# Filler products on TensorE at six places of a two-block transformer kernel, and the last expert's output finished by column halves

### Which function is being tuned?

```python
def reference(x, ...):                       # x: (1, 256, 1024) float32
    x = first_block(x, ...)
    return second_block(x, ...)

def first_block(x, ...):
    for l in range(2):
        h = _rmsnorm(x, norm_mix[l])
        ...                                  # four mixers of h, gated and summed into merged
        x = x + merged @ w_out[l]
        h = _rmsnorm(x, norm_ffn[l])
        if l % 2 == 0:
            x = x + _swiglu(h, ffn_w1[l // 2], ffn_w3[l // 2], ffn_w2[l // 2])
        else:                                # 8 experts of width 1408, the best 2 of each token
            x = x + _moe_ffn(h, router[l // 2], moe_w1[l // 2], moe_w3[l // 2], moe_w2[l // 2])
    return x

def recurrent_block(h, norm_g, w_in, conv_w, conv_b, gate_w, gate_b, lam, w_out):
    u = rmsnorm(h, norm_g)
    z = u @ w_in
    y = jax.nn.gelu(z[..., :LRU_WIDTH])
    xr = causal_conv(z[..., LRU_WIDTH:], conv_w, conv_b)
    hr = rg_lru(xr, gate_w, gate_b, lam)     # gates, then a scan over the tokens
    return (y * hr) @ w_out

def second_block(x, ...):
    h = x
    for layer in range(2):
        if layer < 1:
            h = h + recurrent_block(h, ...)
        else:
            ...                              # shared keys and values, attention
        h = h + swiglu(h, f_norm[layer], f_w_in[layer], f_w_out[layer])
    return h
```

### Which lines change?

It has four parts.

- TensorE gets products whose results nobody reads: `keep_busy(b, n)` writes n products of constants, 256 columns wide, to bank b. There are 5 narrow ones (128 columns of x by the identity) ahead of the first layer's first column products, 2, 3 and 3 wide ones in the routing, 6 behind the last expert's scatter, and 3 in the recurrence ahead of its output products.
- The last expert's output products run over both column halves for seven of the eleven slabs, and then finish the left half before the right one. ScalarE and VectorE scale and split each half by itself, and TensorE scatters and VectorE adds by halves too.
- ScalarE's and VectorE's instructions of the norm behind the experts stand inside both arms of the branch; TensorE's stay behind it.
- The one-element square root that precedes norms 0 and 4 on ScalarE is no longer waited for.

```diff
--- before.py
+++ after.py
@@ -627,6 +627,8 @@
         moe_silu, moe_glu = sem("moe_silu"), sem("moe_glu")
         moe_turned, moe_hidden_hi, moe_hidden_lo = sem("moe_turned"), sem("moe_hidden_hi"), sem("moe_hidden_lo")
         moe_result_hi, moe_result_lo = sem("moe_result_hi"), sem("moe_result_lo")
+        last_half = sem("last_half")
+        HALVES = FT - 4
         moe_scattered, moe_added = sem("moe_scattered"), sem("moe_added")
         RT_A = Steps(sem("router_scalar"), "exp")
         ain_out = sem("ain_out")
@@ -882,7 +884,7 @@
                 if n == 0:
                     act.wait_ge(glu_done, 1)
                 if n in (0, 4):
-                    run(f(small[:, 15:16], small[:, 13:14], ACT.Sqrt))
+                    f(small[:, 15:16], small[:, 13:14], ACT.Sqrt)
                 if n in (2, 6):
                     split(first)
                 square(n, 0, 0)
@@ -1126,6 +1128,7 @@
                         f(glu[:, t % 2, :], banks[:, 4 + t % 4, 0:T], ACT.Silu).then_inc(glu_silu, 1)
                 act.sem_inc(unit_hi, NE * PART_UNITS - 3)
                 split(units.at("lru_in"))
+                norm_after_ffn(4, "a_norm", units.at("lru_in"))
 
             def moe_split(g):
 
@@ -1175,6 +1178,17 @@
                 f(glu[:, s % 2, 0:n], banks[:, s % 2, 0:n], ACT.Silu).then_inc(moe_silu, 1)
 
             def moe_result(e):
+                if e == NE - 1:
+                    act.wait_ge(moe_slot_gate, NE)
+                    act.wait_ge(moe_scattered, 2 * e)
+                    for c in range(2):
+                        if c:
+                            act.wait_ge(unit_used, units.at("moe", MOE_UNITS * NE))
+                        else:
+                            act.wait_ge(last_half, 1)
+                        f(result_parts[0][:, 512 * c:512 * c + 512], bank(4 + c), ACT.Copy,
+                          scale=small[:, 176 + e % 2:177 + e % 2]).then_inc(moe_result_hi, 1)
+                    return
                 act.wait_ge(unit_used, units.at("moe", MOE_UNITS * (e + 1)))
                 act.wait_ge(moe_slot_gate, e + 1)
                 if e:
@@ -1379,7 +1394,6 @@
                         experts_short()
                     with act.Else():
                         experts_crowded()
-            norm_after_ffn(4, "a_norm", units.at("lru_in"))
             lru()
             norm_after_project(5, "f_norm0", units.at("f0"))
             ffn_split("f0")
@@ -1400,6 +1414,11 @@
                 mm(out_, lhsT[0], rhs[1], False, False)
                 return mm(out_, lhsT[1], rhs[0], False, stop)
 
+            def keep_busy(b, count):
+
+                for _ in range(count):
+                    mm(bank(b)[:, 0:256], const("ones"), consts[:, CONSTS["levels"][0]:CONSTS["levels"][0] + 256])
+
             INPUT = (h_hi, h_lo)
             LOWER = (hb_hi, hb_lo)
             RESULT = (m_hi, m_lo)
@@ -1452,6 +1471,10 @@
             def two_tiles(g, out_, src=INPUT, norm=None):
 
                 split_ready(g)
+                if norm == 0:
+                    pe.wait_ge(input_lo, input_part(0, 0, 0))
+                    for _ in range(5):
+                        mm(norm_tile(0, 0, 0)[:, 0:P], const("ident"), x[:, 0, 0:P])
                 for j in range(2):
                     ins = feature_tile(out_[:, j * T:j * T + T], g, j * P, src, None if j else norm)
                 return ins
@@ -1851,6 +1874,8 @@
                                  raw_rows(g, 4)[:, k % 4, :], k == 0, k == KT - 1)
                     return ins
 
+                pe.wait_ge(ag_out, KT)
+                keep_busy(4, 3)
                 pe.wait_ge(LR_V.sem, LR_V.at("done0"))
                 for a in range(TT):
                     for c in range(2):
@@ -2014,15 +2039,25 @@
                              a == 0, a == TT - 1)
                 ins.then_inc(moe_sel_turned, 1)
 
+            def last_scatter():
+                e = NE - 1
+                pe.wait_ge(moe_added, 2 * e)
+                for c in range(2):
+                    pe.wait_ge(moe_result_lo, NE + c)
+                    for r in range(TT):
+                        for i in range(2):
+                            ins = mm(bank((6, 2)[r] + c), sel_turned[:, e % 2, r * P:r * P + P],
+                                     result_parts[i][:, 512 * c:512 * c + 512], i == 0, i == 1)
+                        ins.then_inc(moe_scattered, 1)
+
             def moe_scatter(e, r):
                 pe.wait_ge(moe_result_lo, e + 1)
                 pe.wait_ge(moe_taken, e + 1)
-                last = e == NE - 1 and r == 1
-                if (r or e) and not last:
+                if r or e:
                     pe.wait_ge(moe_added, 2 * e + r)
                 for h in range(2):
                     for i in range(2):
-                        ins = mm(bank((2 if last else 6) + h), sel_turned[:, e % 2, r * P:r * P + P],
+                        ins = mm(bank(6 + h), sel_turned[:, e % 2, r * P:r * P + P],
                                  result_parts[i][:, h * 512:h * 512 + 512], i == 0, i == 1)
                 ins.then_inc(moe_scattered, 1)
 
@@ -2069,21 +2104,36 @@
                         if j == 4:
                             moe_gather(e + 1)
                     pe.wait_ge(moe_slot_gate, min(e + 2, NE))
-                    for k in range(FT):
-                        g = MOE_UNITS * e + FT + k // 2
+                    def out_product(k, b):
+                        g, at = MOE_UNITS * e + FT + k // 2, (k % 2) * D + b * 512
+                        return split_mm(bank(4 + b), [v[:, FT * (e % 2) + k, :] for v in hidden_parts],
+                                        parts_of(units.at("moe", g), at, 512), k == 0, k == FT - 1)
+
+                    def out_ready(k):
                         if k % 2 == 0:
-                            moe_wait_unit(g)
+                            moe_wait_unit(MOE_UNITS * e + FT + k // 2)
                         pe.wait_ge(moe_hidden_lo, IN_SLABS * e + k // 2 + 1)
+
+                    both = FT if e < NE - 1 else HALVES
+                    for k in range(both):
+                        out_ready(k)
                         for b in range(2):
-                            at = (k % 2) * D + b * 512
-                            ins = split_mm(bank(4 + b), [v[:, FT * (e % 2) + k, :] for v in hidden_parts],
-                                           parts_of(units.at("moe", g), at, 512), k == 0, k == FT - 1)
+                            ins = out_product(k, b)
                         if k % 2 or k == FT - 1:
                             ins.then_inc(unit_used, 1)
                         if k == 1:
                             moe_turn(e, IN_SLABS - 1)
-                for r in range(TT):
-                    moe_scatter(NE - 1, r)
+                    if both < FT:
+                        for k in range(both, FT):
+                            out_ready(k)
+                            ins = out_product(k, 0)
+                        ins.then_inc(last_half, 1)
+                        for k in range(both, FT):
+                            ins = out_product(k, 1)
+                            if k % 2 or k == FT - 1:
+                                ins.then_inc(unit_used, 1)
+                last_scatter()
+                keep_busy(4, 6)
 
             def lru():
                 g_ = units.at("lru_gate")
@@ -2338,13 +2388,16 @@
                     RT_P.mark(mm(slots_of(0), const("strict"), chosen[:, 0, 0:NE]), "slots0")
                     mm(bank(2)[:, 0:NE], const("ones"), chosen[:, 0, 0:NE], True, False)
                     router_logits(1, 0)
+                    keep_busy(4, 2)
                     raw_turn(3, 1, 1)
                     mm(slots_of(1), const("ones"), chosen[:, 0, 0:NE], True, False)
                     router_logits(1, 1)
+                    keep_busy(4, 3)
                     pe.wait_ge(RT_V.sem, RT_V.at("chosen1"))
                     RT_P.mark(mm(slots_of(1), const("strict"), chosen[:, 1, 0:NE], False, True), "slots1")
                     RT_P.mark(mm(bank(2)[:, 0:NE], const("ones"), chosen[:, 1, 0:NE], False, True), "counts")
                     moe_gather(0)
+                    keep_busy(4, 3)
                     pe.wait_ge(RT_V.sem, RT_V.at("flag"))
                     with pe.If(pe.value_load(crowded[0:1, 0:1], min_val=0, max_val=1) == 0):
                         experts_short()
@@ -2975,6 +3028,14 @@
                    hidden_parts[0][:, at:at + n, :].bitcast(F32), SUB).then_inc(moe_hidden_lo, 1)
 
             def moe_result(e):
+                if e == NE - 1:
+                    dve.wait_ge(moe_scattered, 2 * e)
+                    for c in range(2):
+                        cs = slice(512 * c, 512 * c + 512)
+                        dve.wait_ge(moe_result_hi, NE + c)
+                        stt(result_parts[1][:, cs], bank(4 + c), small[:, 176 + e % 2:177 + e % 2],
+                            result_parts[0][:, cs].bitcast(F32), MUL, SUB).then_inc(moe_result_lo, 1)
```

(20 more changed lines are left out.)

### What does the profiler show before the change?

How to read it: one execution, slowest core, us unless ns; L and a number is a source line. 1 busy time by engine, 2 the same in 40 slices (tenths; PEclk the granted TensorE clock), 3 DMA queues, 4 the chain that set the end, 5 groups by cost and what they waited for, 6 DMA issues and landing times.

```text
span 1882.8 us, 30019 instructions
## 1 busy us (share of the span) xinstructions
PE 1823.0 (97%) x12698; PEld 1578.3 (84%) x12698; DVE 1403.5 (75%) x1537; ACT 1018.9 (54%) x1208; POOL 148.2 (8%) x161
## 2 busy tenths in 40 slices
PE   7999999999999999999999999899999999799999
PEld 7998898888899889788888888795888898578887
DVE  5988667856598866699999999675867564868674
ACT  5663345433566425577777777566434445755431
POOL 0021000201002100000000000000211000001110
PEclk9999999999999999999999999899999999799999
DMA  7432346453443235489999999454554343016451
GB/s 272 157 108 97 114 178 238 176 201 120 162 156 114 91 113 196 184 338 354 348 349 355 365 347 344 161 179 196 189 188 155 136 166 135 1 68 246 168 214 66
DMA packets 52265, 364.46 MB, mean 194 GB/s; under 512 B 5920, under 2 KB 6048, under 8 KB 9760
## 3 DMA queue, kind: packets, MB, share of 16 engines
q1 hardware_dynamic: 50832, 357.79, 51.3%
q0 software_dynamic: 1296, 4.72, 0.6%
HBM read 360.39 MB, written 2.10 MB: 193 GB/s over the span
## 4 chain that ended last, share of the span: by engine, by line
PE 58%; DVE 5%; ACT 2%; issue 1%; DVEq 0%; ACTq 0%
PE banks L1395 56%; ACT work L830 1%; DVE work L3186 1%; DVE small L3190 1%; PE banks L2035 1%; ACT h_parts L830 0%; DVE more_lo L2381 0%; ACT L830 0%; PE banks L1991 0%; PE banks L2266 0%; DVE work L2763 0%; ACT scr L830 0%; DVE work L2760 0%; DVE ring_lo L2381 0%; DVE h_parts L2438 0%
## 5 line engine op out<-in xcount | busy, mean ns | idle before, releaser
L1395 PE MATMUL banks<-h_parts,high 128*128 128x256 f32 (+1 forms) x2576 | 555.8, 307 | 5.6 <-DVE h_parts L2438 4.8
L1395 PE MATMUL banks<-h_parts,ring_lo 128*128 128x256 f32 x1664 | 469.8, 282 | 0.0
L1395 PEld LDWEIGHTS banks<-h_parts,high 128*128 128x128 f32 x2576 | 418.3, 191 | 35.0 <-issue 10.0
L2381 DVE TENSOR_TENSOR ring_lo<-ring,high 128x2048 fp32r<-128x2048 f32 x154 | 352.5, 2297 | 70.3 <-ACT high L830 68.2
L830 ACT ACTIVATE high<-ring 128x2048 fp32r<-128x2048 f32 x154 | 292.3, 1903 | 73.3 <-DMA ring<-weights_in 66.4
L1395 PEld LDWEIGHTS banks<-h_parts,ring_lo 128*128 128x128 f32 x1664 | 318.0, 191 | 0.1
L830 ACT ACTIVATE work<-banks 128x512 f32<-128x512 f32 (+5 forms) x135 | 86.6, 647 | 260.0 <-PE banks L1395 251.2
L2381 DVE TENSOR_TENSOR more_lo<-more,more_high 128x2048 fp32r<-128x2048 f32 (+1 forms) x86 | 188.6, 2203 | 31.8 <-ACT more_high L830 31.7
L1395 PE MATMUL banks<-h_parts,more_high 128*128 128x512 f32 x592 | 207.7, 394 | 2.0 <-DVE more_lo L2381 1.5
L830 ACT ACTIVATE more_high<-more 128x2048 fp32r<-128x2048 f32 (+1 forms) x86 | 158.0, 1842 | 61.9 <-DMA more<-weights_in 61.7
L830 ACT ACTIVATE glu<-scr 128x256 f32<-128x256 f32 x66 | 27.6, 419 | 219.5 <-DVE scr L2405 219.5
(11 more groups left out here) (277 smaller groups left out, 3075.9 us busy)
## 6 DMA issues: line engine op xcount, KB each, us to landing
ring<-weights_in SPq DMA_DIRECT2D x225, 1024.0 KB, 4.9
more<-weights_in SPq DMA_DIRECT2D x104, 1024.0 KB, 5.7
more<-weights_in SPq DMA_DIRECT2D x8, 512.0 KB, 3.8
ring<-weights_in SPq DMA_DIRECT2D x6, 512.0 KB, 4.2
consts<-consts_in SPq DMA_DIRECT2D x1, 2034.0 KB, 17.2
params<-params_in SPq DMA_DIRECT2D x1, 1162.5 KB, 11.0
x<-x_in SPq DMA_DIRECT2D x2, 512.0 KB, 3.9
normed_rows<-scr POOLq DMA_DIRECT2D x2, 512.0 KB, 11.9
```

What stands on the lines that cost most here:

```text
L1395: return pe.matmul(out_, lhsT, rhs, start=start, stop=stop, **kw)
L2381: tt(lo_of(g), ring_of(g), hi_of(g).bitcast(F32), SUB).then_inc(unit_lo, 1)
```

### How fast was the old version?

| what | value |
|---|---|
| device time, median of 3 runs | 1881.84 us (1880.2 to 1883.36) |
| time of the profiled execution, and its span | 1884.6 us, 1882.8 us |
| PE busy | 1823.0 us (97%), 12698 matmul records |
| PE weight load, DVE, ACT busy | 84%, 75%, 54% |
| mean granted TensorE clock | 0.984 of full speed |
| chain that ended last | PE 58%, DVE 5%, ACT 2% |
| DMA | 364.46 MB, mean 194 GB/s |

### What did the forecast say?

TensorE is busy 97% of the span, so the change can win only where it waits or runs at the lower clock. Terms: -5.0 + 1.5 - 1.2 + 0.6 + 0.3 = -3.8 us, giving 1878.0 us, range 1873.5 to 1883.0 us.

### What happened to the run time?

New time over old: 0.9937, so faster.

| | before | after |
|---|---|---|
| device time, median | 1885.0 us (20 executions) | 1871.86 us (20 executions) |
| profiled execution: time, span | 1884.6 us, 1882.8 us | 1869.12 us, 1867.3 us |
| mean granted TensorE clock of the profiled execution | 0.984 | 0.991 |
| PE busy, matmul records | 1823.0 us, 12698 | 1818.3 us, 12742 |

The ratio of after to before is 0.9937, with a 95% interval of 0.9924 to 0.9949: 11.9 us faster (9.6 to 14.3 us) at 1885.0 us. The forecast was 3.8 us faster.

A forecast was written before the change was run, and what follows sets the result against it.

The forecast's parts named there:

- price for the clock: At the full clock, the norm's products behind the experts gain 1.3 us and the routing gather 2.1 us, before fillers' costs.
- End of the experts: Behind the last expert: norm's products start about 3.7 us earlier, and full clock gives 1.3 us more; 5.0 us gained.
- TensorE's way out of the branch: Behind the experts: it remains for TensorE, whose norm products should still start about 3.7 us earlier.
- VectorE's way out: Falls behind the norm, ahead of the convolution feeding the recurrence's gates: of roughly 3 us, 1.5 us given back.
- Routing: Gather at kept clock takes 3.7 instead of 5.86 us; two fillers ahead of the transposes cost 0.9 us; net 1.2 us gained.
- First stage: Fillers start only about 0.6 us before the wait ends and need about 1.2 us: 0.6 us lost, clock probably not saved.
- Recurrence: Three fillers (1.3 us) start about when TensorE's 2.01 us wait ends; later waits absorb part: 0.3 us lost.

### Why the kernel became 11.9 us faster where 3.8 us were forecast

The main cause is the granted clock of TensorE, and most of that gain is the fillers' work. The kernel after spends on average 39 us of an execution at the lower level (granted clock 0.50, 1.2 GHz), the kernel before 66 us; with everything but the fillers it was 58 us, so about 19 of the 27 us are due to them. Across executions of one kernel a microsecond at the lower level goes with 0.40 us of span, so those 27 us are worth about 10.9 us by estimate, of the 12.0 to 13.9 us by which the means differ (two sets of executions of the kernel before). With the fillers alone added to the kernel before, it became 9.8 us faster (5.5 to 14.1 us), with 22 us less at the lower level and a mean span 8.7 us shorter; with everything but the fillers, 5.1 us faster (1.5 to 8.7 us). With the fillers narrowed to 8 columns the time at the lower level was 67 us again, and the gain over before 6.4 us, with an interval that reaches no change. The Trainium skill ("TensorE: Matmul & The Clock Gate", Part 1) says that a gate halves the array's clock by how busy it has been of late, on a rhythm that does not start with the kernel; the traces agree, in that with no filler in the first stage the clock fell to 0.50 there in three of five profiled executions and held in two.

The step of the forecast that failed is its price for the clock, and with it the 1.5 us that it gave back. It looked for falls of the clock in one execution of the kernel before, let the fillers win 2.1 us in the gather and the norm's products 1.3 us, took 0.9 us back for the routing's fillers and 0.9 us for those of the first stage and the recurrence, and expected nothing from the clock in the first stage or anywhere else. The runs show 27 us less at the lower level in an execution, worth about 10.9 us by estimate, and nothing given back in the recurrence. The direction was right, and so was the mechanism at the end of the experts; the size was not. The forecast also counted from 1881.84 us, the median of three runs, where twenty gave 1885.0 us.

Point by point:

- **End of the experts: right in kind, too small.** The forecast was a gain of 5.0 us here; measured were 6.3 us from the last expert product to the first column product of the recurrence (17.6 to 11.3 us). The first tile's root came 3.7 us earlier relative to the last expert product, as forecast, and the norm's products 4.5 us earlier instead of 3.7 us. From their start to the first column product it takes 4.3 instead of 6.1 us, where 1.3 us less were forecast; ScalarE sets the pace in it, as forecast (it copies out 16 results in 4.23 us without a pause). Taken alone, the column halves took 2.2 us off the whole stretch, the norm inside the arms 2.7 us, the fillers 2.9 us; halves and arms together without fillers 1.5 us; all together 6.3 us (one profiled execution each). Halves and arms together did let the norm's products start 4.1 us earlier without the fillers too, but 2.6 us of that were lost again behind this start, to a second wait of 1.48 us and to a clock of 0.50 in nearly all of the norm. So on this stretch the rearrangement was worth 1.5 us without the fillers and 3.4 us with them.
- **TensorE's way out of the branch was rightly kept as a limit.** After the change the first diagonal was ready at 1199.03 and TensorE's next product started at 1200.93, the last 1.26 us of the wait with nothing in the profile to wait for. The Trainium skill ("Runtime: NRT & Kernel Launch", Instruction fetch mechanics) says that a taken branch out of the fetched stretch stalls the engine for a fetch; the traces agree as far as they go: with the fillers left out TensorE waited 4.20 us at the same place, again for nothing else in the profile, and the instruction queues moved packets meanwhile. From the end of the scatter to the norm's products it took 3.8 us with six wide fillers in between and 4.2 us with none, so these fillers fill a time that is spent either way.
- **VectorE's way out, taken as 1.5 us given back in the recurrence: wrong.** The stretch from the first column product to the projection's first addition took 73.81 us before, 73.85 us after, and 73.85 us with the same move but no fillers. In the trace after, VectorE's first operation of the recurrence starts with no idle time:

```profile
1207.74 4.49 DVE L2434 TENSOR_TENSOR ring_lo<-ring,high 128x2048 fp32r<-128x2048 f32 x2 [1.11 <-ACT high L832]
1212.15 0.17 DVE L3126 TENSOR_SCALAR small<-small 128x8 f32<-128x8 f32 x1
```

  Ahead of that branch's end stand the first line's two long operations (4.49 us), and no idle time shows behind them. Before, the branch's end lay behind a short addition (1.22 us), and 3.12 us of idle time showed. That queued work hides the way out is the likely reading, not one that a run isolated.
- **Routing: net right, 1.1 us for 1.2 us.** The gather's 32 records took 3.84 us instead of 5.86 us, and the two fillers ahead of the transposes cost about what was put down for them (0.9 us). In all six profiled executions without wide fillers there the gather took 5.86 to 6.49 us and the clock fell.
- **First stage: wrong.** Forecast was 0.6 us lost with the clock not saved. The fillers did start at 15.51 us and delayed the first column product by 0.46 us, but the clock stayed at 1.00, and the first result was copied out 0.93 us earlier. That a filler starting so late could hold the clock was thought unlikely with no row for it. In the two profiled executions with wide fillers there the clock held; with none it held twice in five, so these runs do not prove that the fillers held it. Where it held with none, the first result came at 22.04 and 22.12 us, half a microsecond earlier than with the fillers (22.68 us).
- **Recurrence: wrong, but small.** The three fillers were to cost 0.3 us and cost nothing that shows: TensorE waited 1.70 us ahead of them and then no more; before it had waited 2.01 us ahead of its output products and 0.67 us once among them. In two of six profiled executions without wide fillers there the clock fell at that point, and the recurrence took 0.8 and 1.2 us longer.
- **The range was too narrow for a reason of its own.** It was built on one trace, as if its falls of the clock were the kernel's. They differ between executions: the mean granted clock of the kernel before ran from 0.975 to 0.987 over 31 executions.

Not settled: the corrected terms (6.3 + 1.1 + 0.9 us) make 8.3 us, and the measured interval begins at 9.6 us. In the two profiled executions 7.2 us more lie in stretches that the change does not touch. About 1.7 us of that is a fall of the clock near 675 us. Another 1.9 us lies between the first and the last product of the experts, where the clock was 1.00 in both, so that it is not the clock's. It may be the fillers' all the same: this stretch took 401.7 to 402.5 us in the three profiled kernels with fillers in the routing, those of 8 columns among them, and 403.6 to 406.3 us in the five without. Before, TensorE waited there twice for VectorE's low parts of the weights, 0.5 us in all, after for nothing; why is not shown. The longest time at the lower level lies in a late stretch, near 1590 us, that no filler touches: 20 to 44 us in the eight profiled executions, 31 us in that of the kernel before and 28 us in that of the kernel after. Whether the change makes falls in untouched stretches rarer, or 20 executions happened to have fewer, these runs do not tell.

### What carries over to other kernels?

Where TensorE idles for a few microseconds between dense stretches, look at the granted clock of the stretch behind the gap, not only at the gap: behind the experts, with gaps of 2.52 and 4.92 us, the norm's 32 records cost 2.5 us more than at the full clock, and products of constants in the gap brought that back. Judge such a change by the mean clock over many executions, since one trace shows only its own falls. Do not take a filler's busy time in the profile for its effect: fillers of 8 columns showed as busy and left the time at the lower level where it was. When a chain is shortened, ask what the engine that waits at its end must still do by itself (here TensorE's way out of a branch). Try the parts together as well as alone: on this stretch the rearrangement was worth 1.5 us without the fillers and 3.4 us with them. In the time of the whole kernel it came out the other way round, at 5.1 us without and 2.1 us with them, but there the intervals overlap.

### What did the runs show of the hardware that was not expected?

- Fillers of 8 columns kept TensorE's records busy for 1.40 us behind the scatter, and the granted clock was 0.50 all the same; with 2.75 us of 256-column products in the same place it stayed at 1.00. In the kernel before with fillers alone, behind a wait of 2.52 us ahead of the scatter, the clock fell while the 256-column products ran and was back at 1.00 for the norm.
- Without a filler behind the scatter, TensorE's 32 records of the norm were split by a second wait of 0.55 to 1.48 us with nothing in the profile to wait for, in the three kernels that had no filler but a changed order. It was not there in the kernel before, nor with fillers, wide or narrow. Fillers also shift the place of what follows in TensorE's instruction stream, and no run parts the two.
- In a stretch that no edit touches the clock falls at another time in each profiled execution, or not at all: in that of the kernel with halves alone near 619 us, in that of the kernel before near 675 us, in that of the kernel after nowhere between 20 and 1570 us.
